# A transformer step on eight cores: values before scores in the attention loop, reciprocals, weight conversions and fronts moved

## The edit

Four things change. In attention the values and sums of step i are issued before the scores of step i+2, but for the first step of a latent block, which keeps its order. The reciprocals of the sums of blocks 0 to 7 are taken by VectorE in one instruction; those of blocks 8 to 19 stay on ScalarE, as a logarithm and an exponential. Of the 22 conversions issued during the later attention blocks 17 remain; the last five are issued in the first feed-forward round. In the projection stage the front of a tile with one group is placed one group earlier.

```diff
-    _s = FIRST_G[_i] - (4 if is_own(_t) else 5)
+    _s = FIRST_G[_i] - (4 if is_own(_t) else 6)
...
+ACT_REC0 = 8
...
-                if i + 2 < N_AU:
+                late = c == 0 and not BLK[b]["ctx"]
+                if late and i + 2 < N_AU:
                     pe_scores(e, i + 2)
-                if c > 0 or BLK[b]["ctx"]:
+                if not late:
                     pe_values(e, i)
+                    if i + 2 < N_AU:
+                        pe_scores(e, i + 2)
...
-                if c == 0 and not BLK[b]["ctx"]:
+                if late:
                     pe_values(e, i)
...
-            if k >= 1:
-                e.wait_ge(s_nm, k)
-            else:
-                for i in range(4):
-                    e.wait_ge(d_qs[i], 16 * 10)
+            e.wait_ge(s_nm, k)
             e.activation(out=rcp, in_=PSB[bank], func=AF.Ln).then_inc(s_rs, 1)
...
-                    if kind == "sel" and c == u + 2:
+                    if kind == "sel" and c == u + 2 and a[0] >= ACT_REC0:
                         act_reciprocal(e, a[0], a[1], 7)
...
-            e.wait_ge(s_re, k + 1)
+            if b >= ACT_REC0:
+                e.wait_ge(s_re, k + 1 - 2 * ACT_REC0)
+            else:
+                e.wait_ge(s_sb, k + 1)
+                if k >= 1:
+                    e.wait_ge(s_nm, k)
+                else:
+                    for i in range(4):
+                        e.wait_ge(d_qs[i], 16 * 10)
+                e.reciprocal(out=rcp, in_=PSB[bank]).then_inc(s_rs, 1)
+                e.wait_ge(s_rs, k + 1)
...
+            k = N_CONV1
             for z in range(11):
                 for y in range(2):
-                    e.wait_ge(s_S, U_BEG[JOB_B0 + z] + (4, 22)[y])
-                    load_conv(e, N_CONV1 + 2 * z + y)
+                    if y == 0 or z % 2 == 0:
+                        e.wait_ge(s_S, U_BEG[JOB_B0 + z] + (4, 22)[y])
+                        load_conv(e, k)
+                        k += 1
                     if z < 8:
                         load_mod(e, 16 + 2 * z + y)
...
+            for k in range(27, 32):
+                e.wait_ge(s_f1, 8 * (k - 27) + 1)
+                load_conv(e, k)
```

## What the kernel has to compute

```python
u = (_layer_norm(x) * (1.0 + scale1) + shift1).astype(dt)
proj = jnp.einsum('btd,de->bte', u, w_in)
...
s = jnp.einsum('bqkgd,bskd->bkgqs', q_blk, kf) * scale
p = jax.nn.softmax(s, axis=-1)
return jnp.einsum('bkgqs,bskd->bqkgd', p, vf)
...
mix = jnp.einsum('bte,ed->btd', jnp.concatenate([attn, pool], axis=-1), w_out)
x1 = (_layer_norm(DEEPNORM_ALPHA * x + gate1 * mix) * ln1_g + ln1_b).astype(dt)
u2 = (_layer_norm(x1) * (1.0 + scale2) + shift2).astype(dt)
h = jnp.square(jax.nn.relu(jnp.einsum('btd,df->btf', u2, w_ff1)))
f = jnp.einsum('btf,fd->btd', h, w_ff2)
x2 = (_layer_norm(DEEPNORM_ALPHA * x1 + gate2 * f) * ln2_g + ln2_b).astype(dt)
```

## The kernel as it stood

| what | value |
|---|---|
| median of 3 runs | 4064.26 us |
| profiled execution, its time | 4080.51 us |
| its span, slowest core (core 4) | 4079.0 us |
| spans of the 8 cores | 4050.6 to 4079.0 us |
| TensorE busy | 3781.1 us (93%) |
| ScalarE busy | 1491.4 us (37%) |
| VectorE busy | 1247.5 us (31%) |
| GpSimd busy | 257.3 us (6%) |
| mean granted TensorE clock, core 4 | 0.976 |

### Profiler output for the unedited kernel

One profiled execution on the slowest core, in us unless ns is written; L12 is line 12 of the kernel. 1 busy time (PEld: TensorE's weight loads), 2 busy tenths in 40 slices (PEclk: granted clock), 3 DMA queues, 4 the chain that ended last, 5 costly groups with the idle time before them and its releaser, 6 DMA issues.

```text
span 4079.0 us, 54242 instructions; the slowest of 8 cores (4050.6 to 4079.0 us)
## 1 busy us (share of the span) xinstructions
PE 3781.1 (93%) x19261; PEld 1680.6 (41%) x19261; DVE 1247.5 (31%) x2320; ACT 1491.4 (37%) x2671; POOL 257.3 (6%) x275
## 2 busy tenths in 40 slices
PE   2599999999969999899999999999999999999998
PEld 1244444333323333344444444444444444444443
DVE  2237775111222332571222221223221322223113
ACT  1257776888757777431110121102110221012101
POOL 0001010100000000370000000000000000000000
PEclk8799999999989999999999999999999999999999
DMA  9927996986998999537554565557555665456553
GB/s 182 172 87 148 160 165 116 170 137 107 128 130 141 160 141 153 194 140 268 154 177 146 174 227 165 165 146 226 175 175 150 180 218 177 153 171 224 152 151 129
DMA packets 227693, 666.26 MB, mean 163 GB/s; under 512 B 53176, under 2 KB 149912, under 8 KB 168168
## 3 DMA queue, kind: packets, MB, share of 16 engines
q1 hardware_dynamic: 120184, 463.40, 37.4%
q0 software_dynamic: 107248, 199.40, 31.0%
HBM read 741.49 MB, written 125.89 MB: 213 GB/s over the span
## 4 chain that ended last, share of the span: by engine, by line
PE 77%; DMA 6%; ACT 5%; DVE 5%; issue 3%; another core or an unknown queue 2%; POOL 1%; DVEq 0%; SPq 0%; ACTq 0%; POOLq 0%
PE ps L752 27%; PE ps L769 26%; PE ps L614 6%; PE ps L630 5%; PE ps L663 4%; PE ps L535 3%; PE ps L638 2%; DMA big<-w_mod 2%; ACT big L984 2%; DVE big L1061 1%; ACT big L817 1%; PE ps L530 1%; DMA x1s<-big 1%; PE ps L793 1%
## 5 line engine op out<-in xcount | busy, mean ns | idle before, releaser
L752 PE MATMUL ps<-big 128*128 128x512 bf16 x5120 | 1108.8, 380 | 6.7 <-DMA big<-wsc 6.7
L769 PE MATMUL ps<-big 128*128 128x512 bf16 x4864 | 1053.2, 379 | 9.6 <-DVE big L1436 9.6
L752 PEld LDWEIGHTS ps<-big 128*128 128x128 bf16 x5120 | 501.6, 98 | 613.1 <-issue 10.8
L769 PEld LDWEIGHTS ps<-big 128*128 128x128 bf16 x4864 | 474.9, 98 | 580.8 <-issue 11.9
L984 ACT ACTIVATE big<-ps,big 128x1024 bf16<-128x1024 f32 x584 | 631.0, 1113 | 187.4 <-PE ps L614 184.4
L1025 ACT ACTIVATE big<-ps 128x512 f32<-128x512 f32 x320 | 191.1, 597 | 1174.5 <-PE ps L752 1171.6
L1436 DVE TENSOR_TENSOR big<-big 128x512 bf16<-128x512 f32 x320 | 220.7, 692 | 811.4 <-ACT big L1025 811.4
L614 PE MATMUL ps<-big 128*128 128x512 bf16 x1168 | 351.6, 383 | 34.2 <-ACT big L984 33.0
L535 PE MATMUL ps<-big 128*128 128x512 bf16 x1600 | 364.8, 383 | 1.4 <-issue 1.4
L630 PE MATMUL ps<-big 128*128 128x512 bf16 x1168 | 349.2, 381 | 7.1 <-ACT big L963 6.6
L663 PE MATMUL ps<-big 128*128 128x512 bf16 x1280 | 314.1, 386 | 11.0 <-DMA big<-mixs 11.0
(11 more groups left out here) (135 smaller groups left out, 2203.2 us busy)
## 6 DMA issues: line engine op xcount, KB each, us to landing
big<-wsc SPq DMA_DIRECT2D x320, 1024.0 KB, 6.2
wsc<-w_ff POOLq DMA_DIRECT2D x32, 2048.0 KB, 40.5
big<-xs SPq DMA_DIRECT2D x48, 1024.0 KB, 12.0
big<-x1s POOLq DMA_DIRECT2D x36, 1024.0 KB, 13.7
big<-w_mod POOLq DMA_DIRECT2D x32, 1024.0 KB, 28.0
x1s<-big SPq DMA_DIRECT2D x20, 1024.0 KB, 6.0
big<-w_mod POOLq DMA_DIRECT2D x8, 2048.0 KB, 22.9
ys<-big POOLq DMA_DIRECT2D x16, 1024.0 KB, 6.9
```

The costliest lines, as they stand in the source:

```text
L752: m = e.matmul(PSB[j], lhsT=half_v[i % 5][:, kc, j * 128:(j + 1) * 128], rhs=uT2[:, 8 * h + kc, :], start=(h == 0 and kc == 0), stop=(h == ...
L769: m = e.matmul(PSB[4 + t], lhsT=hT[:, q * 8 + kc, t * 128:(t + 1) * 128], rhs=half_v[i % 5][:, kc, :], start=(q == 0 and kc == 0), stop=(q ...
```

## Timing with the edit

Change in run time: +2.6%.

The change made the kernel slower: 4176.23 us median against 4064.25 us, a ratio of 1.0264 with a 95% interval of 1.0227 to 1.03. Single executions of several kernels, on the chips of the experiments above all, were disturbed and far longer; the ratios leave them out, and core 0, on which the stages are read, was undisturbed in every profiled execution. The profiled execution has a span of 4172.1 us on its slowest core, core 0.

The account below looks back on a forecast made before the run. It took ScalarE and TensorE as both nearly full in attention's latent steps without tasks. Loop 90, less reciprocals 12, modulation wait 35 and fronts 8, gave +35 us: 4100 us, range 4045 to 4150, slower by over 0.5% at 0.62.

Parts of the forecast that it names:

- evener fronts: Projection stage: TensorE idles 20.4 us in 300, of which more evenly spaced fronts may recover 8 us.
- The loop in attention: Latent steps without projection or modulation task: 2.9 us a pair against 2.18, about 325 steps, taken as +90 us.
- 0.35 us a step: Attention: the longer loop's claimed price for each latent step without projection or modulation task.
- the 176 steps: Later attention: 16 of 36 steps in each of eleven latent blocks, claimed to have neither projection nor modulation task.
- Conversions: Attention: five fewer conversions and a longer stage should remove most of the 35.4 us modulation weight wait; with some clock, 35 us.
- Reciprocals: Attention: sixteen of forty reciprocals leave ScalarE at 1.2 us each, counted as 12 us of 20 given back.
- The conversions in the feed-forward part: Feed-forward part: the moved conversions run beside matmuls and need not be awaited; no cost was added.

## Looking back

### Why the prediction was wrong

The main cause of the slowdown is the place of the fronts, at about 60 of the 112 us: in the projection stage the transposes of the tiles with one group were put a group earlier, and their statistics could not follow. With the fronts put back alone, the changed kernel fell from 4176 to between 4112.85 and 4117.23 us (from 1.0264 to 1.0110 times the kernel before); with the fronts moved alone, the kernel before reached attention at 781.3 instead of 721.3 us. The second cause is the order of values and scores in attention. Its own price is as large, 61 to 69 us of attention where the conversions had been moved, but other parts of the change took some of it back: with the fronts put back some 45 us were left. The forecast of 4100 us, with a range up to 4150, is close to what the changed kernel takes with the fronts put back. Direction and second cause were right, the main cause was not.

- **The step that failed: evener fronts recover 8 us.** The forecast read the 20.4 us in 300 that TensorE idled as something that spacing could win back; about 58 us were lost instead. What changed was the lead between a tile's statistics and its transposes. Moving the transposes of the one-group tiles a group forward made TensorE want them 3.5 us earlier. The statistics were moved by a slot too, but stand there behind VectorE's work on the queries, and started only 1.3 us after TensorE had begun its last group before the transposes (496.95 against 495.67 us on core 0). Before, VectorE had started them 1.2 us ahead of that group (core 4, VectorE's line and then TensorE's):

```profile
391.04 2.46 DVE L1061 BATCH_NORM_STATS2 big<-big 128x6 f32<-128x512 f32 x4
```

```profile
392.24 3.62 PE L535 MATMUL ps<-big 128*128 128x512 bf16 x16
395.70 0.38 PE L543 MATMUL ps<-big 128*128 128x128 bf16 x4
397.69 1.05 PE L459 MATMUL ps<-big 128*128 128x128 bf16 x16 [1.61 <-ACT big L817]
```

So the lead shrank by 2.5 us. From 400 to 660 us TensorE waited 36.6 us for ScalarE instead of 15.2. Transposes early with the statistics at their old place made it 43.1 us and attention start at 794.0; statistics early with the transposes at their old place made it 17.3 us and 718.1. So the early transposes bring the loss. Whether they would gain anything with statistics two slots earlier was not tested.
- **What the forecast had no term for: the clock behind the waits.** In each pair of tiles two waits of 2.12 and 2.20 us stood with 0.4 us of work between them, and behind them TensorE ran 4 us at a granted clock of 0.50; 16 matmuls took 5.09 us instead of 3.62, 16 transposes 1.87 instead of 1.06. That is 2.3 us a pair, or 32 us as an estimate for the fourteen one-group tiles. Over the whole projection stage those two waits for ScalarE grew by 32.8 us (36.9 to 69.7). The two give 65 us, somewhat above the 58 to 60 measured; the share of the clock is this estimate and was not measured by itself.
- **The loop in attention: right in kind, 90 us taken, 61 to 69 measured.** Values and sums between an exponential and the next scores for the same bank were to make a loop of 2.9 us a pair; 2.87 was measured in a stretch without tasks. The order's price on core 0 was 61.5 us with the conversions moved and 68.5 us with the reciprocals moved as well (954.4 against 885.9). Up to the first output-projection matmul, 36.2 of the 68.5 us arose (281.0 against 244.8 us), after it 32.3. By 0.35 us a step the 176 steps that the forecast counted there should give 62, so half of that did not appear. That job steps hide it would fit, but is not shown.
- **What was given back.** Conversions: the forecast took 35 us off attention, by reading the wait for modulation weights on the slowest core, which had 35.4 us of it; core 0 had only 9.5 us. With five conversions moved alone, attention shortened by 26.4 us on core 0 and by 44.6 on core 4 (939.9 to 895.3). But the new order alone already cut that wait to 0 and 6.2 us on the two cores, and with it in place the moved conversions saved only 20.9 and 10.0 us. Reciprocals: 12 us taken, 8.1 measured with the old order and 1.1 with the new one. That fits exponentials which wait for scores there, so that ScalarE is no longer what limits a step. Adding these terms to the loop as if they were independent was an error of 11 us for the reciprocals, and of 14 to 25 for the conversions.
- **The conversions in the feed-forward part: taken as free, not free.** The forecast had them run beside matmuls without being awaited. The second half of the first round waits once for converted weights, 13.4 us in the changed kernel (core 0) and 14.8 with the conversions moved alone (core 3), and not at all before. The time after attention grew by 16.8 and 11.2 us on core 0, by 14.1 and 16.0 us in the mean of the eight cores.

In sum, the forecast had +43 us for attention, and 34.0 was measured on core 0, 15.0 on core 4, whose trace the forecast was read from, and 28.4 in the mean of the eight cores. That the forecast came near on core 0 owes something to luck: the order alone cost 56.0 us there where 90 was taken, and what the other parts gave back in attention was 22.0 us where 47 was taken. It had -8 for the fronts and about +58 was measured; it had 0 for the feed-forward part and 14 to 17 was measured. That the moved conversions alone make the kernel faster (0.9962, 0.9947 to 0.9977) shows one part of the change worth keeping.

### What to carry to other kernels

In a software pipeline of in-order queues, count for each consumer the time from its producer's actual start to its own, and not the slots in the schedule: moving a consumer one slot forward takes a whole slot from that lead, and its producer may not be able to follow. When two engines are both nearly full, any work put between the release of a buffer and its refill lengthens the loop, even though no engine gets more to do. A gain computed for an engine that another edit of the same change takes off the limit is not to be added.

### What the runs showed of the hardware

- Short interruptions can cost clock. Two waits of 2.12 and 2.20 us with 0.4 us of work between them, once per pair of tiles, brought the mean granted clock of the stage from 0.99 to 0.89. One wait of 5.3 us per pair, with more idle time in sum, brought it to only 0.93. A single wait of about 2 us per pair (17.3 us over nine) left it at 0.99, though behind two of the nine it fell too (0.83 from 470 to 480 us and from 600 to 610 us of core 0); behind the double waits it fell in all nine pairs.
- VectorE's reciprocal of 128x512 from PSUM took 3.36 us, where its multiplication of the same shape out of SBUF took 0.69 us and ScalarE's logarithm and exponential together 1.23 us. The Trainium skill, "VectorE: DVE Perf Modes", under "First, the fixed hardware budget", says that the reciprocal is an iterative division with a repeat count of 8. The trace agrees that it is much slower than a plain operation, at 4.9 times the multiplication.
- How long a core waited for its loads while conversions ran in the background differed from core to core: before, the wait for modulation weights was 9.5 us on core 0 and 35.4 us on core 4; without five of the conversions there was none on either, and the attention stage was the same on all eight within 1.6 us.
